# Hyena, mLSTM and experts in one block: the gated product turned between key products, a modulation row in another bank, VectorE ahead of ScalarE at the last scatter

## The edit

In TensorE's order the four turns of the gated product, which came behind the two context key products, now come in pairs: two turns, a key product, two turns, a key product. The second modulation row is turned in bank 0 instead of bank 1. At the end VectorE multiplies a scattered half as soon as its matmul is done, and ScalarE's square waits for that product, where VectorE waited for the square before; a result waits for its two products by semaphore.

```diff
-            for c in range(NCT):
+            def context_keys(c):
                 b = next_bank()
                 for k in range(KD):
                     x = mm(B[b][:, 0:QK], ht[:, k, c * P:(c + 1) * P], w[:, k, QK:2 * QK], start=(k == 0), stop=(k == KD - 1))
...
-            for i in range(NCH):
+            def product_turned(i):
                 pe.wait_ge(S["v_conv"], 2 * NCH + i + 1)
                 take(i % 2)
                 for c in range(NLT):
...
                 x.then_inc(S["p_utr"], 1)
                 users[i % 2] = (S["a_us"], i + 1)
+
+            for c in range(NCT):
+                product_turned(2 * c)
+                product_turned(2 * c + 1)
+                context_keys(c)
             pe.wait_ge(S["a_qk"], 4)
             for g in range(2):
                 take(g)
...
-            mod_turn(1, 1)
+            mod_turn(1, 0)
             mod_row(2)
...
             for n in range(2 * NLT):
                 c, half = divmod(n, 2)
-                act.wait_ge(S["p_sca"], 8 * (NPAIR - 1) + n + 1)
+                act.wait_ge(S["v_yacc"], 8 * (NPAIR - 1) + n + 1)
                 a.activation(sil[:, half, :], B[SCATTER_BANK[n]][:, :], ACT.Square,
                              accum_out=(sy if half else ss2)[:, c:c + 1]).then_inc(S["a_sy"], 1)
...
-            v.tensor_tensor(two(aff2[:, 1, :]), turned(1, 2, 0), two(v1t[:, R_BMOD + 24:R_BMOD + 32]),
+            v.tensor_tensor(two(aff2[:, 1, :]), turned(0, 2, 0), two(v1t[:, R_BMOD + 24:R_BMOD + 32]),
                             ALU.add).then_inc(S["v_aff"], 1)
...
             def gated(c):
                 for half in range(2):
                     n, h = 2 * c + half, slice(half * CH, (half + 1) * CH)
-                    dve.wait_ge(S["a_sy"], 2 * NLT + n + 1)
-                    link(v.tensor_tensor(y3[:, c, h], B[SCATTER_BANK[n]][:, :], g2p[:, h], ALU.mult))
+                    dve.wait_ge(S["p_sca"], 8 * (NPAIR - 1) + n + 1)
+                    v.tensor_tensor(y3[:, c, h], B[SCATTER_BANK[n]][:, :], g2p[:, h], ALU.mult).then_inc(S["v_yacc"], 1)
 
             def result(c):
+                dve.wait_ge(S["v_yacc"], 8 * (NPAIR - 1) + 2 * c + 2)
                 dve.wait_ge(S["a_fsd"], c + 1)
```

## The program it belongs to

```python
h = modulated_norm(x, pre_norm1, sh1, sc1)            # 512 latent tokens, width 1024
hc = modulated_norm(xc, pre_norm1, csh1, csc1)        # 256 context tokens
z = h @ w_in
zc_ml = hc @ w_in[:, HY_COLS:]                        # context: queries, keys, values, gates only
y_hy = x0 * long_conv(v * x1, k_circ, hy_bias)        # x0, x1, v: short convolutions of z; v * x1 is "the gated product"
y_ml = mlstm_group(z[..., HY_COLS:], zc_ml, ...)      # needs the context's keys kc
x = x + g1 * rmsnorm(concat(y_hy, y_ml) @ w_out, post_norm1)
h2 = modulated_norm(x, pre_norm2, sh2, sc2)           # sh, sc, g: six rows of silu(c) @ w_mod + b_mod
y2 = ec_moe(h2, ...)                                  # 16 experts of 64 tokens each, results scatter-added to 512 rows
out = x + g2 * rmsnorm(y2, post_norm2)
```

## Baseline

| what | value |
|---|---|
| time, median of 3 (lowest, highest) | 1326.19 us (1325.14, 1326.29) |
| profiled execution: time, span | 1325.95 us, 1323.9 us |
| busy share of the span: PE, DVE, ACT, POOL | 91%, 27%, 14%, 2% |
| chain that ended last: PE, DMA, DVE, ACT | 60%, 31%, 5%, 2% |
| PE busy in 177 to 191, 191 to 248, 248 to 330 us | 12.52 of 14, 57.00 of 57, 82.00 of 82 us |
| each expert load (gate, up, down) | 2048 KB |
| VectorE's idle time ahead of the first context key copy | 18.14 us |

### One profiled run, no edit

How to read it: one execution, slowest core, us unless ns; L and a number is a source line. 1 busy time by engine, 2 the same in 40 slices (tenths; PEclk the granted TensorE clock), 3 DMA queues, 4 the chain that set the end, 5 groups by cost and what they waited for, 6 DMA issues and landing times.

```text
span 1323.9 us, 12966 instructions
## 1 busy us (share of the span) xinstructions
PE 1202.8 (91%) x5278; PEld 499.7 (38%) x5278; DVE 351.4 (27%) x632; ACT 189.4 (14%) x394; POOL 30.1 (2%) x56
## 2 busy tenths in 40 slices
PE   5999999999989999998989798898979898897986
PEld 1444454654444353342324234232423422242322
DVE  3775829345450110210201111020102102010213
ACT  2510020034421011010101001010200101010012
POOL 2000020000000001000000000000000000000000
PEclk9999999999999999999999999999999999999999
DMA  9965410306269999999999999999999999999993
GB/s 347 385 230 227 143 64 0 128 1 244 76 266 372 410 430 427 427 427 429 430 428 428 429 429 428 428 428 428 429 430 428 428 429 430 428 428 427 427 428 164
DMA packets 44777, 455.57 MB, mean 344 GB/s; under 512 B 6192, under 2 KB 6304, under 8 KB 16970
## 3 DMA queue, kind: packets, MB, share of 16 engines
q1 hardware_dynamic: 44098, 454.95, 82.3%
q10 hardware_dynamic: 264, 0.11, 0.0%
q0 software_dynamic: 384, 0.07, 0.0%
HBM read 453.02 MB, written 2.10 MB: 344 GB/s over the span
## 4 chain that ended last, share of the span: by engine, by line
PE 60%; DMA 31%; DVE 5%; ACT 2%; issue 1%; POOL 0%; DVEq 0%; ACTq 0%; POOLq 0%
DMA ring<-in_w_exp_up 28%; PE B L1175 15%; PE B L1142 11%; PE B L721 6%; PE B L958 4%; PE B L1080 4%; PE B L842 3%; DMA ring<-in_w_exp_down 3%; PE B L900 2%; PE B L1236 2%; PE B L771 2%; DVE moe L2068 1%; PE B L1157 1%; DVE yacc L2059 1%; PE B L932 1%
## 5 line engine op out<-in xcount | busy, mean ns | idle before, releaser
L1142 PE MATMUL B<-ring,moe 128*64 128x512 f32 x2032 | 455.3, 596 | 76.1 <-DMA ring<-in_w_exp_up 42.1
L1142 PEld LDWEIGHTS B<-ring,moe 128*64 128x64 f32 x2032 | 139.2, 137 | 384.9 <-issue 246.2
L2068 DVE TENSOR_TENSOR moe<-moe,B 64x512 f32<-64x512 f32 x64 | 43.8, 684 | 699.9 <-PE B L1142 698.6
L1175 PE MATMUL B<-ring,moe 128*64 128x512 f32 x1008 | 221.2, 594 | 4.6 <-DMA ring<-in_w_exp_down 4.5
L1175 PEld LDWEIGHTS B<-ring,moe 128*64 128x64 f32 x1008 | 71.0, 137 | 142.9 <-issue 138.1
L1474 ACT ACTIVATE moe<-B 64x512 f32<-64x512 f32 x64 | 37.8, 591 | 413.9 <-PE B L1142 412.7
L721 PE MATMUL B<-ring 128*128 128x512 f32 x192 | 83.6, 594 | 0.0
L1236 PE MATMUL B<-moe 128*128 128x512 f32 x112 | 56.7, 618 | 4.5 <-DVE yacc L2059 4.1
L1080 PE MATMUL B<-moe,xl 128*128 128x128 f32 x448 | 55.0, 281 | 0.0
L1484 ACT ACTIVATE moe<-B 64x512 f32<-64x512 f32 x31 | 18.3, 591 | 251.8 <-PE B L1175 251.4
L1080 PEld LDWEIGHTS B<-moe,xl 128*128 128x128 f32 x448 | 53.9, 196 | 0.0
(11 more groups left out here) (344 smaller groups left out, 793.6 us busy)
## 6 DMA issues: line engine op xcount, KB each, us to landing
ring<-in_w_exp_up SPq DMA_DIRECT2D x64, 2048.0 KB, 31.8
ring<-in_w_exp_gate SPq DMA_DIRECT2D x63, 2048.0 KB, 30.4
ring<-in_w_exp_down SPq DMA_DIRECT2D x63, 2048.0 KB, 34.5
ring<-in_w_in SPq DMA_DIRECT2D x6, 2048.0 KB, 8.6
ring<-in_w_mod SPq DMA_DIRECT2D x10, 1024.0 KB, 7.7
ring<-in_w_mod SPq DMA_DIRECT2D x4, 2048.0 KB, 12.5
fr<-in_w_mod SPq DMA_DIRECT2D x6, 1024.0 KB, 9.2
ring<-in_w_out SPq DMA_DIRECT2D x2, 2048.0 KB, 8.3
```

The costliest lines, as they stand in the source:

```text
L1142: x = mm(B[n][rows, :], xst[:, 2 * q + k, CAP * e2:CAP * (e2 + 1)], w[:, k, n * CH:(n + 1) * CH], start=(q == 0 and k == 0), stop=(q == 3 ...
L1175: x = mm(B[bank][CAP * half:CAP * (half + 1), :], src[:, q // 2, k * P + at:k * P + at + CAP], wd[:, k, half * CH:(half + 1) * CH], start= ...
L2068: v.tensor_tensor(hid[o, n // 2, :], sil[o, n // 2, :], B[n][o, :], ALU.mult).then_inc(S["v_hid"], 1)
```

## On the chip

The kernel needs nearly the same time, 0.2% less.

The changed kernel takes 1322.34 us (median of nine runs, 1320.18 to 1324.54), the kernel before, run beside it, 1325.13 us (nine runs, 1323.85 to 1326.29): 0.998 of its time, interval 0.9971 to 0.9988, or 2.8 us less by the medians. The executions of one kernel differ by up to 4.6 us, in part because TensorE's granted clock falls now in one stretch, now in another, so a part worth 1.5 us is read from stretches of the trace first and from times second.

A forecast was written before the change was run, and what follows sets the result against it. TensorE was taken to bound the kernel up to the router, the 428 GB/s weight stream the experts, VectorE the tail. 1.2 us from TensorE's waits plus 1.2 us in the tail gave 2.4 us less, about 1323.8 us, range 1322.5 to 1325.5.

The forecast's parts named there:

- The sum: Whole kernel: 1.2 us from TensorE's waits near 177 to 190 us plus 1.2 us in the tail, 2.4 us less.
- The most likely case: Whole kernel: time within 0.2% (2.65 us) of the kernel before, chance 0.59.
- The turns between the key products: TensorE around 177 to 190 us: a key product behind each pair of turns removes waits of 0.36 and 0.29 us.
- The other bank for the modulation row: TensorE near 190 us: in bank 0 the row waits for one key copy, saving 0.54 us, leaving 0.29 us.
- The way to the experts: From TensorE's waits through router and experts: the shift arrives whole, the 428 GB/s weight stream running 1.2 us earlier.
- The order of reading in the tail: Tail: VectorE reads before ScalarE's square, so its fourth product starts near 1310.35 instead of 1311.57 us, 1.2 us earlier.
- ScalarE's squares: Tail: squares, some 1.05 us each with statistics, still finish ahead of the results that need them.
- What could have made it slower: Experts: one 2 MB load misses its place in the full stream, costing 4.9 us, for 1328.7 us; slower had chance 0.05.
- VectorE's last result: Tail: VectorE is last, working almost without a gap to this result, so starting 1.2 us earlier shortens the kernel.

The follow-up runs named there:

- TensorE's part alone: Changed kernel with the tail put back, keeping the new turn order and modulation row in bank 0: 1324.26 us, ratio 0.9999 to the kernel before.
- The tail's part alone: Kernel before with only the changed tail, VectorE reading scattered halves first, TensorE's order and bank as before: 1323.68 us, ratio 0.9985.

## Afterwards

### Why the prediction was wrong, and where it was right

The main cause of the outcome: two independent chains of waits became shorter and both gains travel to the end. In the traces TensorE's stretch from the second query product to the first spectrum product fell from 33.91 to 32.34 us, 1.57 us less. VectorE's tail, from the first matmul of the last scatter to the third of its four results, fell from 11.56 to 9.72 us, 1.84 us less, and the end of the kernel follows that result. Together that is 3.4 us. Measured were 2.8 us (1325.13 to 1322.34 us, ratio 0.998); the interval, 0.9971 to 0.9988, is 1.6 to 3.8 us.

**The time.** 1323.8 us was predicted, with 1322.5 as the lower end; 1322.34 us was measured. Two steps made the miss in time. The sum, 2.4 us, was short: it gave 0.65 us for turning the gated product between the key products, which measured 1.08 us, and nothing for VectorE no longer waiting for its own products, which measured 0.70 us. And it was counted down from 1326.19 us, a median of three runs, which nine runs put at 1325.13 us. Of the 1.5 us between forecast and measurement, the base makes 1.1 us and the sum 0.4 us, so the base is the larger miss in the time: 2.4 us below 1325.13 us is 1322.7 us, inside the range. In the mechanism the sum is the larger miss, 1.0 us against the traces. The direction was right. The most likely case, a change of at most 0.2%, ended on the line itself.

**The turns between the key products, predicted 0.65 us.** Mechanism right, size wrong. 0.65 us was the sum of two idle times, 0.36 and 0.29 us. With the interleaving alone the stretch to the first spectrum product took 32.83 us instead of 33.91 us, so it gave 1.08 us. The idle times were read from the modelled end of the matmuls ahead. TensorE's first pair of turns in the kernel before:

```profile
183.92 1.11 PE L794 MATMUL B<-cst_sb,ring 128*128 128x128 f32 x8
```

From start to start a pair of turns with a wait behind it took 1.47 us (183.92 to 185.39 us) and 1.50 us (185.39 to 186.89 us); with a key product behind it, it takes 0.95 us (175.86 to 176.81 us) and 0.96 us. The differences make 1.06 us. Of a matmul's tail, the Trainium skill says in "TensorE: Matmul & The Clock Gate", section "Step-by-step: what each phase is for", that the drain of one matmul overlaps the fill of the next. The trace agrees: eight turning instructions shown as 1.11 us hold the engine for 0.95 us when a product follows.

**The other bank for the modulation row, predicted 0.54 us with 0.29 us left, as the row then waits for one key copy and not two.** Right: the wait ahead of the row fell from 0.83 to 0.34 us, 0.49 us less, and with the row put back in its old bank it was 0.83 us again.

**The way to the experts, predicted without loss.** The traces agree: from the first spectrum product to the first gather 204.72 us in both, and 911.24 against 911.41 us to the last scatter, with the loads at 428 GB/s in both. By time it is less firm. With TensorE's part alone the kernel took 0.9999 of the time before, interval 0.9990 to 1.0008, which leaves out 1.6 us, though the medians differ by 1.1 us; five of its eleven executions ran at a mean clock of 0.995, over 3 us longer than its shortest, and executions of equal clock, compared afterwards, differ by 1.6 us at 0.998 and 2.0 us at 0.995. With four matmuls added in other waits, to both kernels alike, the part was worth 1.6 us (1325.75 to 1324.15 us). So 1.57 us are shown in the trace, and what a timed median keeps of them varied between these runs; that the clock is the whole reason is not shown.

**The order of reading in the tail, VectorE ahead of ScalarE, predicted 1.2 us.** Right: the fourth product starts 3.74 us after the scatter's first matmul instead of 4.95 us. With VectorE reading first, but still waiting for each of its products, it was 10.42 us to the third result, 1.14 us less than before. What the prediction did not count is the wait that was dropped with it. Without it the third result comes 0.70 us sooner again, at 9.72 us, as VectorE begins the next instruction before the last one has ended: a reciprocal starts at 1308.07 us, the product ahead of it ends at 1308.15 us. The Trainium skill, "VectorE: DVE Perf Modes", section "Two Vector instructions with no wait between them", tells when an instruction is held until all earlier ones have finished; this one was not held, and the trace shows the overlap. The same page, section "The DRAIN you can't avoid", measured a row of copies as equally long with a semaphore after each and with one after the last alone; here, where VectorE waits on the semaphore, a pair of products takes 1.41 us against 1.28 us.

**ScalarE's squares, predicted to finish ahead of every result that needs them.** Wrong for one: the last result waits 0.21 us for ScalarE's last root, whose squares now wait 0.53 us themselves, for VectorE's product. No trace shows that this cost time, as the end does not follow the last result.

**What could have made it slower,** an expert load that misses its place, did not show: 428 GB/s in both.

**VectorE's last result, taken in the prediction as what sets the end.** This step failed too. The tail's part alone took 0.9985 of the time before, about 2.0 us less (1.7 us by the medians), while the last result moved by 1.54 us; the interval, 0.9976 to 0.9994, is too wide to tell 1.54 from 1.84 us, so the traces decide. In the traces of all eight kernels 5.65 to 5.75 us pass from the start of the third result to the end of the span, while from the last result it is 3.97 to 4.35 us. Behind the third result come the last three stores, 512 KB and two of 256 KB, and the transfers leave no gap: the DMA engines were 98% busy at 386 GB/s from 1320.5 to 1322.5 us before, and fully busy at 387 GB/s from 1316 to 1318 us after. At that rate the 1 MB takes 2.7 us, by estimate. So the tail is worth 1.84 us in the traces. No run moved the last result alone.

### What to carry to other kernels

Read a wait of TensorE from start to start, not from the idle time in the row: the work ahead of a wait is shown with a tail that the next product would have covered, and here that hid 0.43 us of 1.08. Work that needs nobody's copy belongs behind each pair of turned banks, and of two readers of a bank, the one that carries the end goes first. Let an engine wait on its own instruction only where the next one needs its output. Measure a tail to what the last transfers wait for: here that was the third of four results, and the last one misled by 0.3 us.

### What the runs showed of the hardware

The granted clock fell behind short waits of TensorE in some executions and not in others, with the same instructions around it. Behind waits of 1.50 and 0.69 us its mean was 0.78 over 4 us with the tail's part alone, and 64 matmuls took 15.47 us; behind waits of 1.50 and 0.69 us in the kernel before it stayed at 1.00, and they took 13.95 us. A mean of 0.78 lies between the two levels, 1.2 and 2.4 GHz, so part of the stretch ran at half speed. In the first 50 us the same was seen, 0.73 from 25 to 30 us in the trace before. These two falls cost 1.5 us (15.47 against 13.95 us) and 1.7 us (5.34 against 3.64 us for 32 matmuls), as much as TensorE's half of this change. The Trainium skill, "TensorE: Matmul & The Clock Gate", section "HAM oscillation — how this bites in real kernels", describes such falls behind waits for loads; here they also came behind waits for VectorE. With matmuls added in two of the places no fall was seen there, in two traces, and the kernel was not faster: 1325.75 us, against 1325.51 us without.
